# A new order of the work ahead of x1 in a hybrid decoder layer (NSA, gated DeltaNet, PEER)

## The chip, the cores and the metric

The kernel runs on the 8 NeuronCores of one Trainium2 chip. Each core computes 32 of the 256 tokens and needs nothing from the other cores. The metric is the device time of the slowest core in microseconds. The kernel before takes 269.22 us, the median of three runs (267.86 to 271.33).

## The reference

One layer over x of 256 tokens by 1024 columns, all in float32. First x1 = x + concat(o_a, o_b) @ w_out, where both parts start from the same h = rmsnorm(x) @ w_in:

```python
o_a = _nsa(...)    # 8 query heads in 2 groups: compressed, selected and window attention, each gated
o_b = _gdn(...)    # 4 heads of 128, chunks of 64
x = x + jnp.concatenate([o_a, o_b], axis=-1) @ w_out[l]
x = x + _peer(_rmsnorm(x, ffn_norm[l]), ...)
```

In the DeltaNet part, q, k and v (512 columns each) pass a causal convolution of four taps and silu; q and k are normalised per head; the output follows from a triangular system (I + A)^-1, with A from k k^T, beta and the decay of the gates. Its rows are then normalised and multiplied with silu(z). In the attention part, keys of the selected and the window branch are normalised and rotated, the compressed keys and values come from blocks of 32 tokens through a small two-layer network (w1, gelu, w2).

PEER multiplies the normalised x1 with a query matrix of 1024 by 2048, scores it against two sets of 128 subkeys, takes 16 of the pairs for each of 8 heads, and gathers 128 rows of u and 128 rows of v for each token, each row 1024 wide: gelu of the dot products weights the v rows.

## The kernel before, in words

Each core holds the transposed, scaled x of all 256 columns (HT, eight chunks of 128 rows; a core's own tokens are the last 32 columns, OWN0 to S) and computes whatever its 32 tokens need. All work is cut into **jobs**. A job is one group of matmuls into one of the eight PSUM banks, and what the other engines do with it. `job_list` writes the order by hand; job n uses bank n % 8, and TensorE waits in `begin` until job n - 8 has been evacuated. `full` waits for a job's matmuls, `evacuated` for the release of its bank. Every engine walks through the list in the same order (ScalarE and VectorE through TAKEN, which differs only in rcol and the first kv1), so an engine that waits in one job does nothing of the later ones.

The jobs, with their lines in tensor's program: ssq (sum of squares, L586), kv1 (columns for the compressed branch and the gates a and b, two halves of tokens, L615), k (two jobs of 256 columns each of DeltaNet keys, L607), v and v1 (its values: v(0) 256 columns at L607, v1(0) and v1(1) 128 columns each at L599), kx and kvv (keys and values of the attention branches, for each half of tokens, L615), own (attention queries, branch gates and z of the own tokens, L621), gq and gqt (DeltaNet queries and their transposes, L628, L635), gcol and gb (decays), kk (k k^T of both halves, L654).

The triangular inverse is the **chain**. It goes by levels in blocks: w32(1), p32(1) to w32(4), p32(4) (L681, L688; 32-wide blocks, 64 matmuls of 32x32 each), w5 and p5 (L696, L705), w6 and p6 (L713, L720), then r1, x, r0 (L729, L737 to L741, L746) and og (L753, L756), which gives the DeltaNet output of the own tokens. Each step needs the evacuation of the step before: VectorE for w32, p32, p5 and p6, ScalarE for w5, w6 and r0. `job_list` places fill jobs behind each step.

Fill jobs: h1, h1t, c2k, c2v, kct (the small network and the compressed keys' norm and rotation), kt and qt (transposes of rotated keys and query), s (four score blocks), sc (compressed scores), pt (transposes of the softmax), o (attention output of the four units), pct and oc (the compressed branch's output, added into OC), vtok (DeltaNet values to token order), kc, kq, lq (products for r1 and x, norm of q). ot(0) and y(0) multiply the attention half with w_out; ot(1) and y(1) the DeltaNet half, which needs the norm of og and silu(z). After y(1) VectorE has x1; then h2t, q, sk and the routing, and from there gathers of u and v rows until the end.

VectorE also does the two rotations of the keys (`rotate_keys`, behind w32(1) and p32(1)) and `windows`, the blocks for h1, behind p32(2). A value job's way is: TensorE, VectorE (scale, four convolution taps at L1082 and L1084), ScalarE (silu in place), and then vtok.

All weights live in one buffer W, which later holds the other loads in turn (w1 and the query matrix wq over k's and kv's space, w_out over own's) and at last the ring of gathered rows. SyncE's queue issues all loads; it issues the first fourteen without a wait, and the later ones after `full` of the last reader of their space:

```python
full(sp, "own")
sp.dma_start(flat(WOUT), dram["wout"]).then_inc(load_in["wout"], 16)
full(sp, "h1")
sp.dma_start(flat(WQ[1]), dram["wq"][1]).then_inc(wq_in[1], 16)
```

## Time and profile before

| what | us |
|---|---|
| median of the runs (lowest, highest) | 269.22 (267.86, 271.33) |
| profiled execution, its own time | 268.55 |
| its span, slowest core (core 0) | 266.7 |
| spans of the eight cores | 259.1 to 266.7 |
| start of w32(1) on core 0 | 55.03 |
| start of w5 | 98.46 |
| start of r1 | 114.02 |
| end of y(1), from which x1 follows | 134.14 |

The times count from the first instruction of a core. Busy time of TensorE counts matmuls whose ends are modelled, so at the lower granted clock the same work shows as more busy time. "PEclk" is the share of the 2.4 GHz that was granted. The value in square brackets behind a row of a timeline is the idle time ahead of it and what ended it; "issue" means that the profile shows nothing that the engine waited for.

### The profile page before, as it was taken

The numbers are of one execution on the slowest core, as the hardware profiler recorded it, in microseconds if no ns is written. First come the engines' busy times: TensorE is split into PE (matmuls) and PEld (weight loads), VectorE is DVE, ScalarE is ACT, GpSimd is POOL, SyncE is SP. The second block draws the span as 40 slices with busy tenths as digits, with TensorE's granted clock in tenths as the row PEclk, the third lists the DMA queues.
The fourth block names the chain that finished last, engine by engine and source line by source line (L and its number), as shares of the span: only waits on it lengthen the run. The fifth ranks groups of instructions, "written<-read, shape, count | busy, mean of one in ns | idle before, by whom it ended". The sixth has DMA issues, their size and how long they took to land.

```text
span 266.7 us, 4607 instructions; the slowest of 8 cores (259.1 to 266.7 us)
## 1 busy us (share of the span) xinstructions
PE 187.6 (70%) x1857; PEld 120.1 (45%) x1857; DVE 128.1 (48%) x409; ACT 43.1 (16%) x100; POOL 76.9 (29%) x93
## 2 busy tenths in 40 slices
PE   8899999996966994899897100000598649965863
PEld 8689989873734682798464100000111001222520
DVE  1403867965590745623218783100499679900000
ACT  3435152230010076310012100200000000000000
POOL 3000002210100022000007077775177747745000
PEclk9999999999895997555699855555555555579979
...
GB/s 191 333 349 343 328 354 323 334 251 315 167 305 167 2 267 318 332 349 2 0 2 9 25 197 274 324 336 345 317 336 318 332 338 314 340 323 329 315 271 51
DMA packets 13124, 67.51 MB, mean 253 GB/s; under 512 B 1584, under 2 KB 2608, under 8 KB 11440
## 3 DMA queue, kind: packets, MB, share of 16 engines
...
## 4 chain that ended last, share of the span: by engine, by line
PE 40%; POOL 13%; issue 12%; DVE 11%; another core or an unknown queue 10%; DMA 10%; ACT 3%; POOLq 0%; SPq 0%; DVEq 0%
POOL W L543 13%; PE PS L615 8%; PE PS L607 8%; DMA W<-in_v,E 7%; PE PS L599 3%; DMA E<-in_xt 2%; PE PS L836 2%; PE PS L621 2%; DVE E L1119 2%; PE PS L564 2%; DVE E L1084 1%; PE PS L854 1%; PE PS L628 1%; PE PS L820 1%
## 5 line engine op out<-in xcount | busy, mean ns | idle before, releaser
L890 PE MATMUL PS<-E 96*128 96x512 bf16 x64 | 32.5, 621 | 27.3 <-DVE E L1475 19.0
L1513 DVE SCALAR_TENSOR_TENSOR E<-W,PS 128x1024 f32<-128x1024 f32 x32 | 37.0, 1215 | 5.6 <-issue 4.3
L543 POOL DMA_INDIRECT W<-in_u,E x32 | 30.2, 945 | 22.5 <-issue 8.9
L543 POOL DMA_INDIRECT W<-in_v,E x32 | 30.0, 936 | 15.5 <-issue 12.4
L899 PE MATMUL PS<-W,E 128*32 128x256 f32 x256 | 23.4, 451 | 10.2 <-issue 5.1
L890 PEld LDWEIGHTS PS<-E 96*128 96x128 bf16 x64 | 4.6, 113 | 54.4 <-issue 42.5
L460 POOL TENSOR_TENSOR E<-E,MHALF 128x1 f32<-128x1 f32 (+4 forms) x8 | 6.6, 826 | 56.6 <-DVE E L1343 22.1
L615 PE MATMUL PS<-W,E 128*128 128x256 f32 (+1 forms) x96 | 22.1, 385 | 0.0
L607 PE MATMUL PS<-E,W 128*128 128x256 f32 x96 | 21.2, 379 | 0.0
L899 PEld LDWEIGHTS PS<-W,E 128*32 128x32 f32 x256 | 10.3, 124 | 23.7 <-issue 23.0
L615 PEld LDWEIGHTS PS<-W,E 128*128 128x128 f32 x96 | 17.9, 190 | 2.8 <-DMA W<-in_kv 0.3
L607 PEld LDWEIGHTS PS<-E,W 128*128 128x128 f32 x96 | 18.1, 190 | 2.4
L873 PE MATMUL PS<-C,E 128*32 128x16 f32 x64 | 1.7, 218 | 21.2 <-DVE E L1152 12.5
L1519 DVE TENSOR_TENSOR E<-X,PS 128x256 f32<-128x256 f32 x1 | 0.4, 421 | 30.6 <-PE PS L899 30.6
L479 POOL TENSOR_TENSOR E<-E,PR 128x256 f32<-128x256 f32 x2 | 1.4, 724 | 45.8 <-DVE E L1351 45.8
L1084 DVE SCALAR_TENSOR_TENSOR E<-E,PR 128x256 f32<-128x256 f32 (+1 forms) x36 | 13.1, 405 | 0.6
L1007 ACT ACTIVATE E<-PS 128x256 f32<-128x256 f32 (+5 forms) x23 | 8.4, 393 | 28.8 <-PE PS L564 20.0
L873 PEld LDWEIGHTS PS<-C,E 128*32 128x32 f32 x64 | 1.3, 148 | 21.6 <-issue 21.6
L1060 ACT ACTIVATE E<-E 128x8 f32<-128x8 f32 x4 | 0.8, 209 | 61.8 <-DVE E L1513 43.4
L1475 DVE COPY E<-PS 128x16 f32<-128x16 f32 x2 | 0.3, 175 | 19.9 <-remote 19.3
L564 PE MATMUL PS<-C,E 128*128 128x128 f32 (+2 forms) x39 | 7.8, 320 | 2.6 <-DVE E L1387 1.7
L599 PE MATMUL PS<-E,W 128*128 128x256 f32 x32 | 9.4, 458 | 0.0
(261 smaller groups left out, 280.1 us busy)
## 6 DMA issues: line engine op xcount, KB each, us to landing
...
```

Of the source, the lines that this page charges most:

```text
L460: g.tensor_tensor(a, a, half, ALU.pow).then_inc(signal, 1)
L543: g.indirect_dma_start(ring(n), None, dram["u" if n < OWN else "v"], bass.IndirectOffsetOnAxis(EROW[:, t:t + 1], 0)).then_inc(row_in[n % R ...
L564: last = nc.tensor.transpose(b[0:n, at:at + parts], a, IDENT[0:parts, 0:parts])
L599: last = mm(b[:, 0:S], GK[3][:, c, T * P:(T + 1) * P], HT[:, c], start=c == 0, stop=c == DC - 1)
L607: last = mm(b[:, i * S:(i + 1) * S], GK[n][:, c, i * P:(i + 1) * P], HT[:, c], start=c == 0, stop=c == DC - 1)
L615: last = mm(b[:, 0:hi - lo], HT[:, c, T * P:(T + 1) * P], KVW[n][:, c, lo:hi], start=c == 0, stop=c == DC - 1)
L621: last = mm(b[rows(j), 0:OWNW], HT[:, c, OWN0:S], OWNWT[:, c, j], start=c == 0, stop=c == DC - 1)
L890: last = mm(PS[:, k + i, :], SELX[0:PARTS * OWN, n % PAIRS], HB[0:PARTS * OWN, i * 512:(i + 1) * 512], start=True, stop=True)
L899: last = mm(PS[rows(j), 2 * BSLOTS, 0:YW], COEFZ[:, t], ring(n)[:, j * YW:(j + 1) * YW], start=t == 0, stop=t == OWN - 1)
L1007: release(A(dst, src, ACT.Copy), *job)
L1084: ins = v.scalar_tensor_tensor(out[:, i], src[:, i, j:j + n], w[:, k, j:j + 1], out[:, i], ALU.mult, ALU.add)
L1513: v.scalar_tensor_tensor(JUNK[t % 2], ring(t), 1.0, PS[:, k:k + 2, :].rearrange("p k n -> p (k n)"), ALU.mult, ALU.mult, accum_out=DOTS[:, ...
```

## The change

The list of jobs up to x1 is written anew. kk comes before any value projection, gq before the chain; the 256-wide v(0) and the two v1 jobs become four value jobs v(0) to v(3) of 128 columns, which stand with kvv(0) and kvv(1) behind steps of the chain. Transposes, scores and softmax move later, oc moves behind og. vtok takes two heads of both halves of tokens and not four heads of one half. `windows` moves from behind p32(2) to behind w32(3). The weights kx and kvv become two loads; the order of the first loads and the homes in W are new, the query matrix's second half is loaded in four parts, and SM, SQQ and GQT have other places in the scratch buffer E, which grows by 384 columns. The amount of computation is unchanged.

```diff
@@ job_list @@
-    jobs = [("ssq",), ("kv1", 0), ("rcol",), ("kv1", 1), ("k", 0), ("gcol",), ("gb", 0), ("gb", 1), ("k", 1), ("kx", 0), ("kvv", 0),
-            ("kk", 0), ("kk", 1), ("v", 0), ("kvct", 0), ("kvct", 1), ("kx", 1)]
+    jobs = [("ssq",), ("kv1", 0), ("rcol",), ("kv1", 1), ("k", 0), ("gcol",), ("gb", 0), ("gb", 1), ("k", 1), ("kx", 0),
+            ("kvct", 0), ("kvct", 1), ("kk", 0), ("kk", 1), ("kx", 1), ("gq",)]
 
     for step, fill in (
-            ([("w32", 1)], [("kvv", 1)]),
-            ([("p32", 1)], [("own",)]),
-            ([("w32", 2)], [("v1", 0)]),
-            ([("p32", 2)], [("gq",)]),
-            ([("w32", 3)], [("v1", 1)]),
-            ([("p32", 3)], [("qt",), ("gqt", 0), ("gqt", 1), ("h1",)]),
-            ([("w32", 4)], [("kt", 0), ("kt", 1), ("vtok", 0), ("vtok", 1)]),
-            ([("p32", 4)], [("h1t",), ("kc",), ("kq",), ("lq",)]),
-            ([("w5",)], [("s", 0), ("s", 1), ("c2k",), ("c2v",)]),
-            ([("p5",)], [("s", 2), ("s", 3), ("kct",)]),
-            ([("w6",)], [("pt", 0), ("pt", 1), ("sc",)]),
-            ([("p6",)], [("pt", 2), ("pt", 3)]),
-            ([("r1",)], [("o", 0), ("o", 1)]),
-            ([("x",)], [("o", 2), ("o", 3), ("pct",)]),
-            ([("r0",)], [("oc",)]),
-            ([("og",)], [("ot", 0), ("y", 0)])):
+            ([("w32", 1)], [("own",)]),
+            ([("p32", 1)], [("gqt", 0), ("gqt", 1), ("v", 0)]),
+            ([("w32", 2)], [("v", 1)]),
+            ([("p32", 2)], [("kt", 0), ("kt", 1), ("qt",), ("kq",), ("lq",)]),
+            ([("w32", 3)], [("kvv", 0)]),
+            ([("p32", 3)], [("h1",)]),
+            ([("w32", 4)], [("h1t",), ("s", 0), ("s", 1)]),
+            ([("p32", 4)], [("kvv", 1)]),
+            ([("w5",)], [("c2k",), ("c2v",), ("kc",), ("vtok", 0)]),
+            ([("p5",)], [("v", 2)]),
+            ([("w6",)], [("kct",), ("s", 2), ("s", 3)]),
+            ([("p6",)], [("v", 3)]),
+            ([("r1",)], [("sc",), ("pt", 0), ("pt", 1), ("o", 0)]),
+            ([("x",)], [("vtok", 1), ("pt", 2), ("pt", 3), ("o", 1)]),
+            ([("r0",)], [("pct",), ("o", 2), ("o", 3)]),
+            ([("og",)], [("oc",), ("ot", 0), ("y", 0)])):
         jobs += step + fill
...
-A0, B0 = 0, DC * 2 * GW
+Q0 = DC * 512
+B0 = Q0 + DC * GW
 C0 = B0 + DC * JJ * OWNW
-G0 = C0 + DC * 512
-E0 = G0 + DC * GW
 KV1W = 4 * DH + 2 * GH
-W_COLS = E0 + DC * KV1W
+K0 = C0 + DC * KV1W
+V0 = K0 + DC * 256
+W_COLS = V0 + DC * 768
 RING = W_COLS // D
...
-        GK = [W[:, A0 + i * DC * 256:A0 + (i + 1) * DC * 256].rearrange("p (c n) -> p c n", c=DC) for i in range(4)]
-        W1 = [W[:, at:at + 4096].rearrange("p (m n) -> p m n", m=16) for at in (A0, C0)]
+
+        def part(at, n):
+            return W[:, at:at + DC * n].rearrange("p (c n) -> p c n", c=DC)
+
+        GK = [part(at, 256) for at in (0, DC * 256, V0, V0 + DC * 256)]
+        GQW = part(Q0, GW)
+        W1 = [W[:, at:at + 4096].rearrange("p (m n) -> p m n", m=16) for at in (0, C0)]
         OWNWT = W[:, B0:C0].rearrange("p (c j n) -> p c j n", c=DC, j=JJ)
-        WOUT = W[:, B0:B0 + DC * D].rearrange("p (c n) -> p c n", c=DC)
-        KVW = [W[:, C0:G0].rearrange("p (c n) -> p c n", c=DC), W[:, E0:W_COLS].rearrange("p (c n) -> p c n", c=DC)]
-        GQW = W[:, G0:E0].rearrange("p (c n) -> p c n", c=DC)
-        WQ = [W[:, lo:lo + DC * D].rearrange("p (c n) -> p c n", c=DC) for lo in (A0, C0)]
+        WOUT = part(B0, D)
+        KVW = {"kv1": part(C0, KV1W), "kx": part(K0, 256), "kvv": part(V0 + DC * 512, 256)}
+        WQ = [part(at, D) for at in (0, K0)]
...
-        SM = [take(S, CV_AT + 4 * S + u * S) for u in range(4)]
+        SM = [take(S, NT * 4 * 2 * DH + u * S) for u in range(4)]
...
@@ the loads on SP @@
-            sp.dma_start(flat(KVW[1]), dram["kv1"]).then_inc(kv_in[1], 16)
+            sp.dma_start(flat(KVW["kv1"]), dram["kv1"]).then_inc(kv_in["kv1"], 16)
             sp.dma_start(C[:, 0:NFIRST], dram["consts"][:, 0:NFIRST]).then_inc(load_in["first"], 16)
+            sp.dma_start(flat(GK[0]), dram["gk"][0]).then_inc(gk_in[0], 16)
             sp.dma_start(PR, dram["params"]).then_inc(load_in["params"], 16)
-            for i in range(3):
-                sp.dma_start(flat(GK[i]), dram["gk"][i]).then_inc(gk_in[i], 16)
-            sp.dma_start(flat(KVW[0]), dram["kv0"]).then_inc(kv_in[0], 16)
+            sp.dma_start(flat(GK[1]), dram["gk"][1]).then_inc(gk_in[1], 16)
+            sp.dma_start(flat(KVW["kx"]), dram["kx"]).then_inc(kv_in["kx"], 16)
             sp.dma_start(C[:, NFIRST:], dram["consts"][:, NFIRST:]).then_inc(load_in["consts"], 16)
-            sp.dma_start(flat(GK[3]), dram["gk"][3]).then_inc(gk_in[3], 16)
+            sp.dma_start(flat(GQW), dram["gq"]).then_inc(load_in["gq"], 16)
             sp.dma_start(L, dram["local"]).then_inc(load_in["local"], 16)
             sp.dma_start(OWNWT.rearrange("p c j n -> p (c j n)"), dram["own"]).then_inc(load_in["own"], 16)
-            sp.dma_start(flat(GQW), dram["gq"]).then_inc(load_in["gq"], 16)
+            sp.dma_start(flat(GK[2]), dram["gk"][2]).then_inc(gk_in[2], 16)
+            sp.dma_start(flat(KVW["kvv"]), dram["kvv"]).then_inc(kv_in["kvv"], 16)
+            sp.dma_start(flat(GK[3]), dram["gk"][3]).then_inc(gk_in[3], 16)
 
             full(sp, "k", 1)
             sp.dma_start(flat(W1[0]), dram["w1"][0]).then_inc(w1_in[0], 16)
             sp.dma_start(X, dram["x"]).then_inc(load_in["x"], 16)
             sp.dma_start(FG, dram["fg"]).then_inc(load_in["fg"], 16)
             sp.dma_start(flat(SUBK), dram["subk"]).then_inc(load_in["subk"], 16)
-            full(sp, "kvv", 1)
+            full(sp, "kx", 1)
             sp.dma_start(flat(W1[1]), dram["w1"][1]).then_inc(w1_in[1], 16)
-
             full(sp, "own")
             sp.dma_start(flat(WOUT), dram["wout"]).then_inc(load_in["wout"], 16)
 
             full(sp, "h1")
-            sp.dma_start(flat(WQ[1]), dram["wq"][1]).then_inc(wq_in[1], 16)
-            full(sp, "v1", 1)
             sp.dma_start(flat(WQ[0]), dram["wq"][0]).then_inc(wq_in[0], 16)
+            for n, reader in enumerate((("h1",), ("v", 1), ("v", 3), ("kvv", 1))):
+                full(sp, *reader)
+                at = slice(n * 2 * D, (n + 1) * 2 * D)
+                sp.dma_start(flat(WQ[1])[:, at], dram["wq"][1][:, at]).then_inc(wq_in[1], 16)
 
...
@@ tensor @@
-                elif kind == "v1":
-                    pe.wait_ge(gk_in[3], 16)
+                elif kind == "v":
+                    pe.wait_ge(gk_in[2 + T // 2], 16)
                     for c in range(DC):
-                        last = mm(b[:, 0:S], GK[3][:, c, T * P:(T + 1) * P], HT[:, c], start=c == 0, stop=c == DC - 1)
-                    end(last)
-                elif kind in ("k", "v"):
-                    n = a[0] + (2 if kind == "v" else 0)
-                    pe.wait_ge(gk_in[n], 16)
+                        last = mm(b[:, 0:S], GK[2 + T // 2][:, c, T % 2 * P:(T % 2 + 1) * P], HT[:, c], start=c == 0, stop=c == DC - 1)
+                    end(last)
+                elif kind == "k":
+                    pe.wait_ge(gk_in[T], 16)
                     pe.wait_ge(s["ht_ready"], DC)
                     for i in range(2):
                         for c in range(DC):
-                            last = mm(b[:, i * S:(i + 1) * S], GK[n][:, c, i * P:(i + 1) * P], HT[:, c], start=c == 0, stop=c == DC - 1)
+                            last = mm(b[:, i * S:(i + 1) * S], GK[T][:, c, i * P:(i + 1) * P], HT[:, c], start=c == 0, stop=c == DC - 1)
                     end(last)
...
                 elif kind == "vtok":
-                    pe.wait_ge(s["silu_ready"], 5)
-                    transposes(b, [CV[:, 4 + h, T * P:(T + 1) * P] for h in range(GH)])
+                    pe.wait_ge(s["silu_ready"], 4 + 2 * T)
+                    transposes(b, [CV[:, 4 + 2 * T + i, t * P:(t + 1) * P] for i in range(2) for t in range(NT)])
                 elif kind == "w32":
...
@@ scalar @@
-                elif kind == "v1":
-                    act.wait_ge(s["conv_ready"], 4 + T)
-                    A(CV[:, 6 + T], CV[:, 6 + T], ACT.Silu).then_inc(s["silu_ready"], 1)
-                elif kind in ("k", "v"):
-                    if job != ("k", 0):
-                        silu(a[0] + (2 if kind == "v" else 0))
+                elif kind == "v":
+                    act.wait_ge(s["conv_ready"], 3 + T)
+                    A(CV[:, 4 + T], CV[:, 4 + T], ACT.Silu).then_inc(s["silu_ready"], 1)
+                elif kind == "k" and T == 1:
+                    silu(1)
...
-                    if kind == "gq":
+                    if kind == "h1":
...
                 elif kind == "vtok":
                     full(act, *job)
                     act.wait_ge(s["vscale_ready"], 1)
-                    for h in range(GH):
-                        ins = A(VB[:, T, h], b[:, h * P:(h + 1) * P], ACT.Copy, scale=vscale[:, T, h:h + 1])
+                    for n in range(4):
+                        h, t = 2 * T + n // 2, n % 2
+                        ins = A(VB[:, t, h], b[:, n * P:(n + 1) * P], ACT.Copy, scale=vscale[:, t, h:h + 1])
                     release(ins, *job)
                 elif kind == "own":
...
@@ vector @@
-                elif kind == "v1":
-                    full(dve, *job)
-                    qp = QP[:, 6 + T:7 + T]
+                elif kind == "v":
+                    full(dve, *job)
+                    qp = QP[:, 4 + T:5 + T]
                     release(v.tensor_tensor(qp[:, 0, CONV_K - 1:CONV_K - 1 + S], b[:, 0:S], RSTD, ALU.mult), *job)
                     evacuated(dve, *job)
-                    conv(CV[:, 6 + T:7 + T], qp, [10 + T], S).then_inc(s["conv_ready"], 1)
-                elif kind in ("k", "v"):
-                    n = a[0] + (2 if kind == "v" else 0)
+                    conv(CV[:, 4 + T:5 + T], qp, [8 + T], S).then_inc(s["conv_ready"], 1)
+                elif kind == "k":
                     full(dve, *job)
                     dve.wait_ge(s["qp_zero"], 1)
                     evacuated(dve, "rcol")
-                    qp = QP[:, 2 * n:2 * n + 2]
+                    qp = QP[:, 2 * T:2 * T + 2]
                     release(v.tensor_tensor(qp[:, :, CONV_K - 1:CONV_K - 1 + S], b.rearrange("p (b t) -> p b t", b=2),
                                             bc(RSTD, 1, [P, 2, S]), ALU.mult), *job)
                     evacuated(dve, *job)
                     dve.wait_ge(load_in["params"], 16)
-                    conv(CV[:, 2 * n:2 * n + 2], qp, [4 + 2 * n, 5 + 2 * n], S).then_inc(s["conv_ready"], 1)
+                    conv(CV[:, 2 * T:2 * T + 2], qp, [4 + 2 * T, 5 + 2 * T], S).then_inc(s["conv_ready"], 1)
...
                 if job in (("w32", 1), ("p32", 1)):
                     rotate_keys(0 if job[0] == "w32" else 1)
-                if job == ("p32", 2):
+                if job == ("w32", 3):
                     windows()
```

## Rows read from the trace of the kernel before

**Rows 1.** The page, core 0: busy time of the engines, and one group.

```profile
PE 187.6 (70%) x1857; PEld 120.1 (45%) x1857; DVE 128.1 (48%) x409; ACT 43.1 (16%) x100; POOL 76.9 (29%) x93
...
L607 PE MATMUL PS<-E,W 128*128 128x256 f32 x96 | 21.2, 379 | 0.0
```

**Rows 2.** The list of cores: span and mean granted clock.

```profile
core 0: 266.7 us, clock 0.763
core 1: 265.2 us, clock 0.753
```

**Rows 3.** Stretches of core 0: length, busy of engines (PE, PEld, DVE, ACT, POOL), PEclk, DMA.

```profile
8.46:41.84 33.38, 33.38 (x172) 29.13 (x173) 16.02 (x40) 12.48 (x21) 0.87 (x2) 1.00 1.03 340
...
55.03:72.57 17.54, 15.07 (x289) 10.65 (x289) 9.37 (x30) 2.81 (x6) 2.43 (x3) 0.90 0.71 247
72.57:98.46 25.89, 20.76 (x478) 15.46 (x478) 14.64 (x42) 4.93 (x18) 0.46 (x1) 0.87 0.55 173
98.46:107.86 9.40, 4.57 (x105) 3.05 (x98) 5.42 (x23) 5.95 (x13) 2.67 (x6) 0.76 0.97 313
107.86:114.02 6.16, 6.08 (x43) 5.52 (x43) 3.77 (x14) 2.80 (x9) 0.00 (x0) 0.50 1.05 332
114.02:126.28 12.26, 12.26 (x69) 11.55 (x68) 3.30 (x16) 1.35 (x5) 0.00 (x0) 0.50 0.44 178
126.28:134.14 7.86, 6.94 (x73) 3.68 (x73) 2.15 (x7) 0.56 (x2) 0.56 (x1) 0.72 0.00 0
134.14:266.66 132.52, 68.78 (x538) 23.48 (x536) 59.66 (x181) 5.88 (x16) 64.93 (x70) 0.67 0.78 256
```

**Rows 4.** Timeline of PE, core 0: start, us, operation, count, idle before.

```profile
65.35 2.34 PE L621 MATMUL PS<-W,E 128*32 128x262 f32 x18 [2.06 <-issue]
...
72.57 0.75 PE L688 MATMUL PS<-E 32*32 32x32 f32 x64
...
82.57 0.31 PE L681 MATMUL PS<-E 32*32 32x32 f32 x4 [5.02 <-issue]
...
82.81 5.43 PE L599 MATMUL PS<-E,W 128*128 128x256 f32 x16
...
113.06 1.11 PE L564 MATMUL PS<-C,E 128*128 128x128 f32 x4
```

**Rows 5.** The same timeline on core 1.

```profile
57.51 0.75 PE L681 MATMUL PS<-E 32*32 32x32 f32 x64
...
71.16 0.80 PE L688 MATMUL PS<-E 32*32 32x32 f32 x64
...
79.32 0.25 PE L681 MATMUL PS<-E 32*32 32x32 f32 x4 [3.13 <-issue]
...
128.86 1.93 PE L836 MATMUL PS<-W,E 128*32 128x256 f32 x32 [0.46 <-ACT E L1007]
```

**Rows 6.** DVE on core 0: kk, rotations, own, gqt, a value, og, oc.

```profile
42.93:52.07 9.14, 8.57 (x44) 1.00 0.95 329
59.59:63.88 4.29, 4.08 (x13) 1.00 0.87 299
68.23:71.57 3.34, 2.44 (x10) 0.85 0.49 157
91.39:94.74 3.35, 3.14 (x19) 1.00 0.01 2
72.67:75.00 2.33, 2.18 (x6) 1.00 0.78 239
126.40:128.94 2.54, 1.73 (x6) 0.50 0.00 0
125.37:125.84 0.47, 0.47 (x2) 0.50 0.00 0
```

**Rows 7.** Groups of ACT on core 0: a table load, the values' silu.

```profile
L1037 ACT ACT_TABLE_LOAD x1 | 1.3, 1283 | 0.0
...
L978 ACT ACTIVATE E<-E 128x256 f32<-128x256 f32 x2 | 0.8, 417 | 20.3 <-DVE E L1084 20.3
```

More of the change, by code:

```diff
@@ L228, in build @@
         PS = ctx.enter_context(nc.psum_tensor("PS", [P, BANKS, 512], F32))
-        E_COLS = 21920
+        E_COLS = 22304
         E = sb("E", E_COLS)
@@ L291, in build @@
         QC, EG, QD, DU = (take(GH * OWN).rearrange("p (h t) -> p h t", h=GH) for _ in range(4))
-        SQQ = take(GH * OWN, QP_AT + 4 * QPW).rearrange("p (h t) -> p h t", h=GH)
+        SQQ = take(GH * OWN).rearrange("p (h t) -> p h t", h=GH)
         HG = KR[:, 0].rearrange("p h d -> p (h d)")[:, 0:2 * 2 * 2 * NC16].rearrange("p (c k n) -> p c k n", c=2, k=2)
-        GQT, HS = (take(256, TMP2_AT + i * 256) for i in range(2))
+        GQT, HS = take(256), take(256, TMP2_AT)
         KC, KC2, KC3, KC4 = take(DH), take(2 * DH), take(DH), take(DH)
@@ L353, in build @@
         load_in = {n: sem(f"{n}_in") for n in loads}
-        xt_in, kv_in, w1_in, wq_in = ([sem(f"{n}_in{i}") for i in range(2)] for n in ("xt", "kv", "w1", "wq"))
+        xt_in, w1_in, wq_in = ([sem(f"{n}_in{i}") for i in range(2)] for n in ("xt", "w1", "wq"))
+        kv_in = {n: sem(f"{n}_in") for n in ("kv1", "kx", "kvv")}
         gk_in = [sem(f"gk_in{i}") for i in range(4)]
@@ L606, in run @@
                         for c in range(DC):
-                            last = mm(b[:, i * S:(i + 1) * S], GK[n][:, c, i * P:(i + 1) * P], HT[:, c], start=c == 0, stop=c == DC - 1)
+                            last = mm(b[:, i * S:(i + 1) * S], GK[T][:, c, i * P:(i + 1) * P], HT[:, c], start=c == 0, stop=c == DC - 1)
                     end(last)
                 elif kind in ("kx", "kvv", "kv1"):
-                    n = int(kind == "kv1")
-                    pe.wait_ge(kv_in[n], 16)
+                    pe.wait_ge(kv_in[kind], 16)
                     pe.wait_ge(s["ht_ready"], DC)
-                    lo, hi = {"kx": (0, 256), "kvv": (256, 512), "kv1": (0, KV1W)}[kind]
+                    n = KV1W if kind == "kv1" else 256
                     for c in range(DC):
-                        last = mm(b[:, 0:hi - lo], HT[:, c, T * P:(T + 1) * P], KVW[n][:, c, lo:hi], start=c == 0, stop=c == DC - 1)
+                        last = mm(b[:, 0:n], HT[:, c, T * P:(T + 1) * P], KVW[kind][:, c], start=c == 0, stop=c == DC - 1)
                     end(last)
@@ L749, in run @@
                     pe.wait_ge(s["rt_ready"], 1)
-                    for t in range(NT):
-                        evacuated(pe, "vtok", t)
+                    for i in range(2):
+                        evacuated(pe, "vtok", i)
                     for h in range(GH):
@@ L848, in run @@
                     evacuated(pe, "h2t")
-                    for i in (1, 0):
-                        pe.wait_ge(wq_in[i], 16)
+                    pe.wait_ge(wq_in[0], 16)
+                    pe.wait_ge(wq_in[1], 64)
                     for c in range(DC):
@@ L1567, in prepare @@
         "gk": np.stack([rows(w_in[:, qkv0 + GW + n * 256:qkv0 + GW + (n + 1) * 256]) for n in range(4)]),
-        "kv0": rows(np.concatenate([kvcols(2), kvcols(4), kvcols(3), kvcols(5)], 1)),
+        "kx": rows(np.concatenate([kvcols(2), kvcols(4)], 1)), "kvv": rows(np.concatenate([kvcols(3), kvcols(5)], 1)),
         "kv1": rows(np.concatenate([kvcols(0), kvcols(1), w_in[:, a0 + GH:a0 + 2 * GH], w_in[:, a0:a0 + GH]], 1)),
```

## The prediction

> **What bounds the kernel now.** I read the list of cores first, then the stretch table of the slowest core cut at the steps of the chain, then the timelines of TensorE (PE) on two cores, then VectorE (DVE) and ScalarE (ACT). Core 0 is the slowest, 266.7 us, core 1 close behind [rows 2]. PE is busy 70% of the span [rows 1]. The stretch table shows where the rest lies: from the first w32 step at 55.03 to x1 at 134.14 PE is busy 66 of 79 us, and the last 132.5 us, from x1 on, hold nothing that the change touches [rows 3]. So the change is worth what it moves x1, on the core that ends last.
>
> Two things cost time inside the 79 us. **Stalls in the middle of a job**: own stops for 2.06 us after 46 of 64 matmuls, w32(3) for 5.02 us after 60 of 64, with no semaphore between [rows 4]. Between the stops lie 508 matmuls and weight loads (18 matmuls of own, w32(2), v1(0), p32(2), gq, 60 of w32(3), each with its load). Core 1 stops at the same matmul for 3.13 us and not in own [rows 5]. I take this for late instruction pages, about 254 instructions each: the boundary before w32(3)'s falls in p32(2), near 72.9 on core 0 and 71.5 on core 1, and PE goes on 9.6 and 7.8 us later, while the weight loads run at 173 to 247 GB/s averaged over those stretches [rows 3]. The Trainium skill (Runtime: NRT & Kernel Launch, Instruction fetch mechanics) has fetches in blocks of 256 instructions and calls them mostly hidden; the trace agrees on the spacing and not on the hiding. By that rule the page terms below would be zero and the sum 1.1 us smaller. **The clock**: it is 0.87 to 0.90 while dense projections are dealt out and 0.50 from w6 to og [rows 3]; sixteen passes of v1(1) after the stall took 5.43 us [rows 4], against 3.5 (21.2 / 6) for as many in the L607 group [rows 1].
>
> **The change, part by part**, on core 0's time axis.
> *Loads.* The same bytes from the same queue. The new order asks for nothing before it had landed in the old one at like positions; I cost it at nothing from 8 to 50 us. Its cover is the loads' lead over PE; if a load is late by one 1 MB part, that costs some 3 us (1 MB at 340 GB/s [rows 3]). wq's second half comes in four parts, the last two after v(3), near 103: 2 MB there is 6 to 7 us, and q needs it at 136.
> *To w32(1).* kvv(0) and v(0) go, gq comes, and kk still waits for the keys' silu. DVE's work on kk takes 9.14 us [rows 6]; it can begin earlier by 0 to 3.5 us (the job ahead that goes); I take 1.3, since the silu ends only about 2 us before the old kk. It ends near 50.8, and nothing is left on PE ahead of w32(1), which starts at 50.9 and not at 55.03. Gain 4.1.
> *w32(1) to p32(2).* Now 17.54 us on core 0 with a page stall in it [rows 3], 13.65 on core 1 without [rows 5]. After the change DVE sets it. PE does w32(1) and own, 4.4 us, ACT's silu of z and the hand-over add 0.6 (estimate from the 0.42 of [rows 7]). Then DVE has in its queue, ahead of w32(2)'s evacuation: own 3.34, p32(1) and the second rotation 2.5 (4.29 less one rotation of 1.76), gqt with its convolution 3.35, v(0) 2.33, and the evacuation 0.4 [rows 6]: 5.0 + 12.0 = 17.0. PE has only v(0) and v(1), 6.9, and small jobs beside it, and idles about 4 us. p32(2) starts at 67.95, against 72.57. On core 1 it is at 70.4, against 71.16: where no page was late, the early start is spent here.
> *p32(2) to w5.* PE is the bound: p32 and w32 steps 5 x 0.7, kt to lq 1.85, kvv(0) and kvv(1) 2 x 3.5, h1 3.7, h1t and two s 1.05: 17.05. To this a late page. By the spacing of 254 the boundaries fall in p32(2), near the end of kvv(0), at h1's end, late in p32(4) and in p5. With core 1's 7.8 from boundary to use, the kvv(0) one costs 1.1 to 2.5; I take 1.1, and 1.6 for the half clock behind it (v1(1)'s 5.43 less 3.5 is 1.9). Sum 19.7, against 25.89 [rows 3]. w5 at 87.65.
> *w5 to w6.* w5, c2k, c2v, kc, vtok(0), p5 3.35 and v(2) 3.5: 6.85, against 9.40. The waits for the compressed keys' norm go: c2k to kct now has v(2) over it. w6 at 94.5.
> *w6 to r1.* ACT takes v(2)'s silu ahead of w6's evacuation. DVE needs 2.33 for v(2), ACT 0.42 for its silu [rows 6, 7] and 0.6 for w6 (estimate, twice the silu's columns), so p6 starts 3.55 us behind v(2) while PE has w6, kct and two s, 1.9. p6 1.0, v(3) 3.5: 8.0, against 6.16. r1 at 102.5.
> *r1 to the end of og.* The same order problem again: r1's copy and the softmax stand behind v(3)'s silu. 2.45 (DVE), silu 0.42, table load 1.28 [rows 7], and r1's copy, exp and pt's copy, together 0.9 (estimate, smaller tiles than the silu's 0.42 each): o(0) starts 5.05 us behind v(3). From there the old content at half clock: 12.26 less r1 1.7 and oc 0.7, plus eight transposes 2.2 (four took 1.11 [rows 4]): 12.1. Together 17.2, against 12.26. End of og at 119.7.
> The table load follows from the functions: exp and silu alternate three times now. The trace shows 1.283 us for one load [rows 7]. The Trainium skill (ScalarE: Activation LUTs, Table sets: the hidden batching unit) asks to batch calls by set, which speaks against this order; four more loads are 5.1 us of ACT by it. Only the one before sc's exp lies on the path; if silu's set held exp, the sum would be 1.28 smaller.
> *og to x1.* oc moves behind og. DVE runs og's norm chain, 2.54, and only then oc, 0.47 [rows 6], so ot(0) and y(0), which covered that chain, wait for it. y(0) starts 4.1 us behind og and not 0.86. 7.86 + 3.2 = 11.1, at the old clock. x1 at 130.8.
>
> **Sum.** Core 0: 130.8 against 134.14, a gain of 3.3, of which the old 5.02 stall is the larger part. Core 1 starts 2.5 later [rows 5], x1 at 133.3 against 130.79 there, 2.5 lost, and its span becomes 267.7. The other cores stalled like core 1, so core 1 and its like end last: 1.0 more than the 266.7 now. The profiled execution took 268.55; plus 1.0 is 269.6. The median of the runs shown is 0.67 above that execution: **270.3 us**. Over or under 2%, 5.4 us, is about what a measurement of this kernel can tell from no change.
>
> **The forecast's own case, 0.48**, 267 to 274: no page later than 7.8, half clock in the tail as now.
>
> **Rival 1, the clock holds, 0.15.** The projections keep PE dense until v(3), and the tail then runs at full clock. Half-clock work in the tail of the sum is 12.1 + 3.6 (y(0)), of which about half, 7.8, goes; with the 1.6 behind kvv(0) 9.4 in all: 261. For it: the narrow steps behind h1 lie in a stretch that had 0.87 in spite of the stall [rows 3]. Against: the 5 us hole behind v(3) comes just before the narrow steps, and after such holes the clock fell.
>
> **Rival 2, late pages in PE-bound places, slower, 0.20.** Place: kvv(0) and p5. If both pages take core 0's 9.6 us, the first costs 2.2 more than in the sum, the second comes at 93.5 where PE wants it at 90.4, 3.1 lost, and the v behind runs at half clock, 1.95: 7.2 in all, 277.5. It decides once pages cost 4.3 us more than in my sum (274.6). For it: with wout released right after own at 55 the loads up to it, 25 MB at 340 GB/s [rows 3], run without a gap to about 76, and wq's start at 82. Against: only core 0 showed 9.6.
>
> **Rival 3, both small costs absent, 0.17.** Page in time at kvv(0), no half clock there, no load before sc: 2.7 + 1.3 less, 266.3. That the loads' order does nothing on the early stretch belongs here too.
>
> **Numbers.** The range goes from rival 1 to rival 2, 262 to 277.5, since 0.35 lies in them. Faster by over 2% (under 263.8): most of rival 1, 0.15. Slower (over 274.6): rival 2 and the upper end of the main case, 0.22. Within: 0.63.
>
> **What would show it.** w32(1) near 51 on core 0; DVE without a gap from own's evacuation to w32(2)'s, PE idle 1 to 4 us before p32(2); a stop inside or next to kvv(0); p6 waiting on ACT; a hole of 3 us before o(0), behind a table load; y(0) starting 4 us after og. Wrong would be: w5 before 85 (pages or clock better), a clock above 0.7 between r1 and og, r1 before 99, or a wait on a weight load before 50.

## The result, and the profile after

The changed kernel takes **275.12 us**, the median of four runs (274.04 to 275.86), against 269.8 for the kernel before in the same comparison (267.86 to 271.33). The ratio is 1.0188 with a 95% interval of 1.0097 to 1.0279: slower, by an amount whose interval reaches from under 1% to nearly 3%. The forecast was 270.3, range 262 to 277.5. Executions of this kernel fall into a faster and a slower state; the medians in this document are over all of them, the ratios with their intervals over the faster ones alone. The profiled execution took 274.04 us, with these spans:

```profile
core 0: 270.2 us, clock 0.770
...
core 6: 272.2 us, clock 0.743
```

The slowest core is core 6 now, 272.2 against core 0's 266.7 [rows 2]. The next view is its stretch table, cut at the same steps as [rows 3], from w32(1) on: to p32(2), to w5, to w6, to r1, to the end of og, to x1, to the end. Columns: the stretch, its length, busy time of TensorE's matmuls (PE), weight loads (PEld), VectorE, ScalarE and GpSimd (instructions in brackets), granted clock, DMA share, GB/s.

```profile
52.70:69.86 17.16, 13.62 (x292) 10.00 (x293) 13.73 (x51) 1.47 (x5) 3.04 (x4) 1.00 1.03 343
69.86:90.20 20.34, 20.32 (x445) 16.53 (x446) 11.85 (x28) 6.11 (x15) 1.12 (x3) 0.83 0.64 224
90.20:102.34 12.14, 8.92 (x118) 7.24 (x117) 2.79 (x12) 5.07 (x11) 1.54 (x4) 0.86 0.94 287
102.34:110.58 8.24, 6.54 (x54) 5.59 (x54) 4.84 (x13) 4.67 (x8) 0.00 (x0) 1.00 0.40 158
110.58:127.05 16.47, 13.04 (x81) 12.28 (x79) 6.19 (x25) 4.80 (x14) 0.00 (x0) 0.64 0.33 128
127.05:138.60 11.55, 8.21 (x79) 4.69 (x75) 2.53 (x9) 0.55 (x2) 0.56 (x1) 0.63 0.00 0
138.60:272.20 133.60, 77.61 (x536) 20.29 (x536) 60.92 (x181) 5.88 (x16) 64.95 (x70) 0.59 0.77 254
```

The last stretch is as long as before (mean over the cores 132.8 after x1, 132.5 before), so the whole difference lies ahead of x1. One core is a poor witness here, because the start of w32(1) comes at about 50.7 on some cores and at 52.7 on others, in every execution and not always on the same ones. The table below therefore also has means over the eight cores, from the starts of the steps in TensorE's timelines; the forecast was made on core 0's axis.

| stretch | before, mean | after, mean | before, core 0 | forecast, core 0 | after, core 0 |
|---|---|---|---|---|---|
| start of w32(1) | 56.3 | 51.7 | 55.0 | 50.9 | 52.5 |
| w32(1) to p32(2) | 14.7 | 17.2 | 17.5 | 17.05 | 17.2 |
| p32(2) to w5 | 24.0 | 21.1 | 25.9 | 19.7 | 21.0 |
| w5 to w6 | 9.4 | 9.3 | 9.4 | 6.85 | 11.6 |
| w6 to r1 | 6.2 | 9.3 | 6.2 | 8.0 | 8.3 |
| r1 to the end of og | 12.3 | 16.4 | 12.3 | 17.2 | 16.5 |
| end of og to x1 | 8.0 | 11.5 | 7.9 | 11.1 | 11.5 |
| x1 | 130.8 | 136.4 | 134.1 | 130.8 | 138.5 |

On the mean the new order is 4.7 ahead at w32(1), 5.1 at w5 and 5.2 at w6 (95.1 to 89.9, 104.4 to 99.2), 2.1 at r1, and 5.6 behind at x1. The last three stretches, from w6 on, cost 10.8 us.

Where TensorE stands still, its timeline on core 6 shows (start, busy time, line, operation, count; in brackets the idle time ahead and what ended it; the rows at 93.38 and 96.82 are one job cut in two):

```profile
69.86 0.74 PE L695 MATMUL PS<-E 32*32 32x32 f32 x64 [3.05 <-issue]
...
93.38 0.22 PE L712 MATMUL PS<-E 32*32 32x32 f32 x2
96.82 0.21 PE L712 MATMUL PS<-E 32*32 32x32 f32 x1 [3.22 <-issue]
...
97.00 5.41 PE L608 MATMUL PS<-E,W 128*128 128x256 f32 x16
...
105.98 1.11 PE L727 MATMUL PS<-E 64*64 64x64 f32 x16 [1.70 <-issue]
107.03 3.72 PE L608 MATMUL PS<-E,W 128*128 128x256 f32 x16
...
115.68 1.09 PE L827 MATMUL PS<-E 128*128 128x64 f32 x4 [3.43 <-issue]
...
130.27 0.45 PE L573 MATMUL PS<-C,E 128*128 128x128 f32 x1 [2.42 <-issue]
131.17 3.64 PE L843 MATMUL PS<-W,E 128*32 128x256 f32 x32 [0.46 <-ACT E L1013]
```

Five holes: ahead of p32(2), inside p5 (no semaphore stands there), ahead of p6, ahead of o(0), and ahead of y(0). The first waits for VectorE, whose evacuation of w32(2) starts only 0.5 us before p32(2):

```profile
69.34 0.42 DVE L1307 TENSOR_TENSOR E<-PS,C 128x256 f32<-128x256 f32 x1
```

The 5.02 stop in w32(3) of [rows 4] is gone from all cores. v(2) at 97.00 runs for 5.41 us and v(3) at 107.03 for 3.72: the same sixteen matmuls, the first behind a hole of 3.2 us and at a mean granted clock of 0.68, the second at 1.00.

The holes before p6 and o(0) are told by ScalarE's timeline of the same core:

```profile
104.85 0.42 ACT L985 ACTIVATE E<-E 128x256 f32<-128x256 f32 x1 [6.06 <-DVE E L1091]
105.29 0.59 ACT L1013 ACTIVATE E<-PS 64x512 f32<-64x512 f32 x1
105.90 1.28 ACT L1044 ACT_TABLE_LOAD   x1
...
108.31 1.28 ACT L985 ACT_TABLE_LOAD   x1
113.19 0.42 ACT L985 ACTIVATE E<-E 128x256 f32<-128x256 f32 x1 [3.60 <-DVE E L1091]
113.52 0.26 ACT L982 ACTIVATE E<-PS 128x128 f32<-128x128 f32 x1
113.79 1.28 ACT L1051 ACT_TABLE_LOAD   x1
115.08 0.23 ACT L1051 ACTIVATE E<-E 128x32 f32<-128x32 f32 x1
```

w6 ends by 103.5, but its evacuation (L1013) starts at 105.29, right behind v(2)'s silu (L985), which waited for VectorE's convolution. r1's copy (L982) stands in the same way behind v(3)'s silu, and the softmax's exp behind a table load.

### The profile page after: what moved, and what is told of

Same layout as the page of the kernel before. It is cut to its first block, busy times and chain, and to the rows that moved or that the text cites. A ratio compares the mean times of both kernels' runs of the same rounds, so it can differ in the third digit from the quotient of the medians.

```text
span 272.2 us, 4616 instructions; the slowest of 8 cores (266.1 to 272.2 us)
## 1 busy us (share of the span) xinstructions
PE 195.9 (72%) x1857; PEld 116.8 (43%) x1857; DVE 129.8 (48%) x410; ACT 48.6 (18%) x105; POOL 77.1 (28%) x93
## 4 chain that ended last, share of the span: by engine, by line
PE 39%; DMA 32%; issue 11%; DVE 9%; POOL 8%; ACT 1%; SPq 0%; DVEq 0%
DMA W<-in_v,E 21%; POOL W L552 7%; DMA W<-in_u,E 7%; PE PS L608 6%; PE PS L622 6%; PE PS L615 5%; DMA W<-in_kv 4%; PE PS L843 2%; PE PS L573 2%; PE PS L628 1%; PE PS L861 1%; PE PS L782 1%; PE PS L827 1%; PE PS L688 1%; PE PS L695 1%
## 5 line engine op out<-in xcount | busy, mean ns | idle before, releaser
L906 PE MATMUL PS<-W,E 128*32 128x256 f32 x256 | 32.2, 589 | 22.5 <-DMA W<-in_v,E 22.5
L1519 DVE SCALAR_TENSOR_TENSOR E<-W,PS 128x1024 f32<-128x1024 f32 x32 | 38.1, 1219 | 8.4 <-DMA W<-in_u,E 6.8
L897 PE MATMUL PS<-E 96*128 96x512 bf16 x64 | 32.5, 621 | 12.0 <-DVE E L1519 10.5
L906 PEld LDWEIGHTS PS<-W,E 128*32 128x32 f32 x256 | 7.1, 134 | 47.8 <-issue 47.8
L622 PE MATMUL PS<-W,E 128*128 128x256 f32 (+1 forms) x96 | 23.9, 405 | 0.2 <-DMA W<-in_kv 0.2
L622 PEld LDWEIGHTS PS<-W,E 128*128 128x128 f32 x96 | 19.0, 202 | 3.5 <-DMA W<-in_kv 0.6
L608 PEld LDWEIGHTS PS<-E,W 128*128 128x128 f32 x64 | 12.9, 208 | 3.0 <-issue 0.9
L1013 ACT ACTIVATE E<-PS 128x256 f32<-128x256 f32 (+5 forms) x23 | 8.5, 395 | 28.0 <-PE PS L573 15.9
L615 PEld LDWEIGHTS PS<-E,W 128*128 128x128 f32 x64 | 12.1, 190 | 1.6
L573 PE MATMUL PS<-C,E 128*128 128x128 f32 (+2 forms) x39 | 8.0, 330 | 3.3 <-issue 2.4
L583 PE MATMUL PS<-ONES 128*128 128x128 f32 x40 | 8.0, 377 | 1.0 <-DVE EPSC L1487 1.0
## 6 DMA issues: line engine op xcount, KB each, us to landing
W<-in_wq SPq DMA_DIRECT2D x1, 4096.0 KB, 16.4
W<-in_kv SPq DMA_DIRECT2D x1, 1056.0 KB, 10.6
```

What stands on the lines that cost most here:

```text
L573: last = nc.tensor.transpose(b[0:n, at:at + parts], a, IDENT[0:parts, 0:parts])
L583: mm(b[:, 0:P], ONES, ONES, start=True, stop=True)
L608: last = mm(b[:, 0:S], GK[2 + T // 2][:, c, T % 2 * P:(T % 2 + 1) * P], HT[:, c], start=c == 0, stop=c == DC - 1)
L615: last = mm(b[:, i * S:(i + 1) * S], GK[T][:, c, i * P:(i + 1) * P], HT[:, c], start=c == 0, stop=c == DC - 1)
L622: last = mm(b[:, 0:n], HT[:, c, T * P:(T + 1) * P], KVW[kind][:, c], start=c == 0, stop=c == DC - 1)
L897: last = mm(PS[:, k + i, :], SELX[0:PARTS * OWN, n % PAIRS], HB[0:PARTS * OWN, i * 512:(i + 1) * 512], start=True, stop=True)
```

## The experiments

All runs are compared with the kernel before on the same chip. "x1" is the mean over the eight cores of the one profiled execution; for the changed kernel it is 136.4. The changed kernel's ratio is 1.0188 (1.0097 to 1.0279), so that a single edit's gain of 2 to 3 us is not clear of noise in the times alone; there the traces decide. Theory A: from w6 on the time went to the order of the side work on ScalarE and VectorE (the silus ahead of w6 and r1, oc behind og), and to the p5 page. Theory B: it went to the clock and to pages alone, and the order of the side work is hidden.

### oc back ahead of og

```diff
-            ([("r0",)], [("pct",), ("o", 2), ("o", 3)]),
-            ([("og",)], [("oc",), ("ot", 0), ("y", 0)])):
+            ([("r0",)], [("pct",), ("o", 2), ("o", 3), ("oc",)]),
+            ([("og",)], [("ot", 0), ("y", 0)])):
```

> The new order, but oc goes back ahead of og (behind o(3)); nothing else. Theory (the norm chain of og is uncovered because VectorE runs it before oc): from the end of og to x1 takes 8.2 us and not 11.5, y(0) starts 0.9 us behind og, x1 3.2 us earlier on every core, 271.9 us. Rival (y(0) must wait for something else, such as w_out or ScalarE): the stretch stays at 11.5 and the time at 275.

Measured: 272.44 us, 2.7 under the changed kernel, ratio 1.0082 (1.0046 to 1.0118); x1 132.9, 3.6 earlier. TensorE's timeline on core 0:

```profile
127.69 0.48 PE L573 MATMUL PS<-C,E 128*128 128x128 f32 x1
128.62 2.67 PE L843 MATMUL PS<-W,E 128*32 128x256 f32 x32 [0.46 <-ACT E L1013]
```

ot(0) (L573) follows og at once; the 2.42 us hole is gone, y(0) stands 0.9 behind og and not 4.1, and the end of og to x1 takes 7.5 on the mean and not 11.5. The trace shows this term of the sum, on the path in full.

### ScalarE takes the silus of v(2) and v(3) later

ScalarE walks through a list of its own, in which both stand behind pt(1).

```diff
+LATE = [("v", 2), ("v", 3)]
+ACT_TAKEN = [j for n in TAKEN if n not in LATE for j in ([n] + (LATE if n == ("pt", 1) else []))]
...
-            for job in TAKEN:
+            for job in ACT_TAKEN:
```

> The new order for all engines but ScalarE, which takes the silu of v(2) and v(3) only behind pt(1). Theory (those silus and the table switches around them hold up w6's copy and the softmax): p6 starts about 2 us behind w6's start and not 3.7, o(0) about 1.7 us earlier, and three table loads fewer (2 loads between h1t and x, then one); x1 3.4 us earlier, 271.7 us. Rival (VectorE is what they wait for, being in the value convolutions at the same time): the table loads go, but x1 moves by less than 1 us.

Measured: 270.33 us, 4.8 under the changed kernel, ratio 1.0021 (0.9985 to 1.0056); x1 131.4, 5.0 earlier, more than expected. p6 starts 1.9 behind w6 and not 3.7, w6 to r1 takes 6.5 and not 9.3, r1 to the end of og 13.9 and not 16.4. Of the 2.8 us from w6 to r1, 1.8 are the hole ahead of p6; the other 1.0 is the clock, which comes back with it: v(3) takes 3.7 us on all eight cores, where five of the changed kernel's needed 5 or more. The page stop in p5 stays, 1.2 to 2.8 us on five cores. ScalarE on core 1 (lines stand two further down than in the changed kernel):

```profile
102.62 0.59 ACT L1015 ACTIVATE E<-PS 64x512 f32<-64x512 f32 x1 [3.79 <-PE PS L722]
...
111.30 0.23 ACT L1053 ACTIVATE E<-E 128x32 f32<-128x32 f32 x1 [2.07 <-DVE E L1413]
...
112.10 1.28 ACT L987 ACT_TABLE_LOAD   x1
```

w6's evacuation waits for TensorE alone now (L722 is w6's line here), and from w6 on one table load is left, behind r1's copy and the exp. What is late next is the exp, for VectorE (2.07 us), which still does v(3)'s convolution first.

### Is it the order, or the table loads?

This run has the order of the last one at both places but keeps the alternation of functions: v(2)'s silu right behind w6's evacuation, v(3)'s right behind r1's copy.

```diff
+BEHIND = {("w6",): LATE[0], ("r1",): LATE[1]}
+ACT_TAKEN = [j for n in TAKEN if n not in LATE for j in ([n] + ([BEHIND[n]] if n in BEHIND else []))]
```

> The new order, ScalarE takes v(2)'s silu behind w6 and v(3)'s behind r1: the copies no longer wait for the silus, but exp and silu still alternate as often as in the new order (four table loads between h1t and x as there, where the kernel with both silus behind pt(1) has two). It separates order from table loads. Theory of loads on the path: p6 1.9 us behind w6 as there, but x still 5.8 us behind r1 and not 4.4, x1 2 to 3 us later than in that kernel, 273. Rival (the loads hide in waits): x 4.4 us behind r1, time within 1 us of 270.3.

Measured: 272.02 us, ratio 1.0107 (1.0 to 1.0213); x1 132.7. p6 is as early as in the last run (1.9 behind w6), but x starts 5.5 behind r1 and not 4.4 (5.9 in the changed kernel). ScalarE on core 7 (lines three further down):

```profile
109.62 0.28 ACT L985 ACTIVATE E<-PS 128x128 f32<-128x128 f32 x1 [1.62 <-PE PS L739]
109.92 1.28 ACT L988 ACT_TABLE_LOAD   x1
111.22 0.42 ACT L988 ACTIVATE E<-E 128x256 f32<-128x256 f32 x1
111.65 1.28 ACT L1054 ACT_TABLE_LOAD   x1
```

From r1's copy to exp, which follows at 112.94, ScalarE is never idle: two loads of 1.28 us and the silu between them. So w6 to r1 is a matter of order, and behind r1 the loads are on the path, though most of their time covers the 2.07 us that exp would wait for VectorE anyway: they cost 1.1 us at x and 1.3 at x1. The two medians differ by 1.7 us, but the intervals of the two ratios overlap. The changed kernel has one of these two loads in idle time, ahead of v(3)'s silu, so this price is not its own. The Trainium skill (ScalarE: Activation LUTs, Table sets: the hidden batching unit) asks to batch the calls by set. The trace agrees for the loads behind r1, and shows no price for the two behind w6 (w6 to r1 takes 6.5 us with them and without).

### wq's parts asked for later

The first wq load waits for v(2) and not for h1; the parts behind it in SyncE's queue follow.

```diff
-            full(sp, "h1")
+            full(sp, "v", 2)
             sp.dma_start(flat(WQ[0]), dram["wq"][0]).then_inc(wq_in[0], 16)
```

> The new order, but the loads of wq are issued only once v(2) has been computed, not after h1, so no weights load while TensorE works from w32(4) to p5. Theory (the stop inside p5, at recorded instruction 2236 of TensorE, is an instruction page that is late behind the load): the stop of 2.1 to 3.2 us on cores 0, 1, 5, 6 goes, v(2) no longer runs at half clock there, w5 to w6 falls from 10.7 to about 7.5 on those cores, slowest core 3 to 4 us earlier, 271.5 us. Rival (the stop does not depend on the load): it stays, and the time with it, 275; or wq comes too late for q, then q starts later than 2 us behind x1.

Measured: 272.74 us, 2.4 under the changed kernel, ratio 1.0114 (1.007 to 1.0158); x1 134.5, 2.0 earlier. The stretches from w5 to w6 and from w6 to r1 on core 6, columns as above:

```profile
88.57:95.60 7.03, 7.03 (x117) 5.96 (x116) 2.79 (x12) 5.08 (x11) 1.55 (x4) 1.00 0.00 0
95.60:105.50 9.90, 8.20 (x54) 6.75 (x54) 4.84 (x13) 4.67 (x8) 0.00 (x0) 0.83 0.96 353
```

With nothing loading (DMA share 0.00), TensorE does w5 to w6 without a gap in 7.0 us, on all eight cores, where the four stopping cores of the changed kernel need 9.6 to 12.4. In the four kernels of the new order that load wq behind h1 and keep the rest of the list (the changed one and the three of oc, the silus and the table loads) a stop of 0.4 us or more stands there on 16 of 32 cores; in the three that load it behind v(2) (this one and the two at the end) on none of 24. So the stop in p5 comes from the loads beside it.

The trace also shows what TensorE waits for. The DMA queues of the changed kernel's core 6 (packets, MB, share) carry weights alone from 86.4 to 94.3; from 94.3 to 96.8, where the stop ends, they hold one thing more:

```profile
q1 hardware_dynamic: 30, 0.98, 114.9%
q8 instruction: 1, 0.02, 2.5%
```

That packet of instructions has 16,384 bytes and lands at 95.62; TensorE goes on at 96.82, 1.2 us behind. Each of the 96 stops of 0.4 us or more that stand at such places, in all ten traces of this case, ends 1.1 to 1.6 us behind the landing of a packet like this one. So these are pages of instructions, and late.

Part of the gain is lost again at once: v(3) now takes 5.22 us behind the 1.70 us hole before p6, at a mean of 0.83 of the clock, where the changed kernel's core 6 had 3.72. The query matrix isn't late: q starts 2.0 behind x1 as before.

### gqt and the small products moved out of VectorE's way

w32(1) to p32(2) is bound by VectorE. Here gqt goes behind p32(3), kq and lq behind kvv(1).

```diff
-            ([("p32", 1)], [("gqt", 0), ("gqt", 1), ("v", 0)]),
+            ([("p32", 1)], [("v", 0)]),
-            ([("p32", 2)], [("kt", 0), ("kt", 1), ("qt",), ("kq",), ("lq",)]),
+            ([("p32", 2)], [("kt", 0), ("kt", 1), ("qt",)]),
-            ([("p32", 3)], [("h1",)]),
+            ([("p32", 3)], [("gqt", 0), ("gqt", 1), ("h1",)]),
-            ([("p32", 4)], [("kvv", 1)]),
+            ([("p32", 4)], [("kvv", 1), ("kq",), ("lq",)]),
```

> The new order, but gqt with its convolution moves from behind p32(1) to behind p32(3), and kq, lq behind kvv(1). Theory (VectorE sets the stretch from w32(1) to p32(2)): p32(2) starts 13.8 us behind w32(1) and not 17.1, and x1 comes 3.3 us earlier, 271.8 us. Rival (what is won there is lost to late instruction pages or to the clock behind it, since TensorE then issues the same instructions in less time while weights load): the first stretch shortens by 3.3, the one from p32(2) to w5 grows by as much, and the time stays within 1 us of 275.

Measured: **278.88 us, ratio 1.0317** (1.0264 to 1.037), the slowest of all; x1 139.6. My expectation fell. The stretch itself went as expected, 13.7 and not 17.2, but then TensorE stopped again and again. Timeline of core 3:

```profile
68.15 0.37 PE L695 MATMUL PS<-E 32*32 32x32 f32 x19 [0.63 <-issue]
...
76.91 0.57 PE L695 MATMUL PS<-E 32*32 32x32 f32 x43 [2.61 <-issue]
...
83.16 0.62 PE L688 MATMUL PS<-E 32*32 32x32 f32 x49 [1.50 <-issue]
...
91.54 5.43 PE L622 MATMUL PS<-W,E 128*128 128x256 f32 x13 [5.01 <-issue]
```

And the stretches between these stops:

```profile
68.15:76.85 8.70, 5.77 (x125) 4.68 (x125) 5.94 (x10) 1.60 (x5) 0.00 (x0) 1.00 0.99 337
76.85:83.10 6.25, 4.75 (x126) 3.28 (x125) 4.02 (x20) 1.22 (x4) 0.45 (x1) 1.00 0.38 146
83.10:91.50 8.40, 3.37 (x124) 2.65 (x125) 3.46 (x11) 3.82 (x8) 0.00 (x0) 0.89 0.96 315
91.50:103.20 11.70, 9.74 (x125) 8.19 (x124) 2.30 (x12) 3.42 (x9) 2.66 (x6) 0.78 0.96 309
```

Each holds 124 to 126 matmuls and 124 or 125 weight loads. With TensorE's few waits and branches in the trace counted too, the distance from stop to stop is 256 entries each time, give or take one. In the kernel before, the stops in own, w32(3) and p5 stand 512 and 768 entries apart, to within one; in every kernel stops stand at these same places of the count, whatever job is there. So a page is 256 instructions, and it arrived here 8.7, 6.3, 8.4 and 12 us behind the stop before. TensorE was busy for 5.8, 4.8 and 3.4 us of the first three, so it stood; the quickest arrival comes with the lowest DMA share, 0.38. The gain of 3.5 us went into pages, and more with it. The share alone doesn't set the arrival, though: on cores 3, 4 and 7 of the changed kernel the page of p5 was in time 7.1 us behind the boundary, beside loads at a share of 0.98 to 1.00, and core 6 waited 10.5 at the same share. What makes the difference between cores stays open.

### The same lever in the old order

In the kernel before, only the load of w_out is moved, behind v1(1); nothing of the new order.

```diff
-            full(sp, "own")
+            full(sp, "v1", 1)
             sp.dma_start(flat(WOUT), dram["wout"]).then_inc(load_in["wout"], 16)
```

> The kernel before, old order, with one edit: the load of w_out is issued behind v1(1) and not behind own. Theory (instruction pages arrive late while weights load): the stop at recorded instruction 1468 of TensorE, inside w32(3), 2.2 to 5.0 us on all eight cores before, goes or falls under 0.5 us, v1(1) runs at full clock, 3.6 us and not 5.4; x1 3.5 to 5 us earlier, about 265.5 us, less what a later wq costs: q must not start later than 2.1 us behind x1. Rival (the stop belongs to the dense narrow matmuls, not to the load): it stays, 269.7.

Measured: 267.87 us, ratio 0.9991 (0.9945 to 1.0038), where 265.5 us was expected. The mechanism is there, the time isn't. TensorE on core 6:

```profile
74.48 0.75 PE L681 MATMUL PS<-E 32*32 32x32 f32 x64
...
86.70 0.38 PE L688 MATMUL PS<-E 32*32 32x32 f32 x20
89.98 0.58 PE L688 MATMUL PS<-E 32*32 32x32 f32 x44 [2.90 <-issue]
```

w32(3) runs through its 64 matmuls on every core and w32(3) to p32(3) falls from 9.3 to 4.3 us; v1(1) behind it, which took 5.2 to 6.7 us on seven cores, takes 3.7 on all. But on seven cores a stop of 0.7 to 3.0 us stands in p32(4) now, two pages on, and on cores 1, 2, 4, 5 and 7 one of 1.2 to 3.8 us in p5 (0.9 to 2.2 on all eight before). In the profiled execution x1 is 4.8 earlier (126.0), but that execution is the quickest of its kernel's ten, 264.99 us. The runs together show no gain. How much of the difference is chance in the arrival of pages stays open.

### All three mends, and one more

The first version joins oc ahead of og, the late silus and the late wq. The second adds a list for VectorE too, in which v(3) stands behind sc:

```diff
+DVE_TAKEN = [j for n in TAKEN if n != ("v", 3) for j in ([n] + ([("v", 3)] if n == ("sc",) else []))]
```

> The new order with three edits together: oc ahead of og, the silus of v(2) and v(3) on ScalarE behind pt(1), and the loads of wq issued behind v(2). Theory (three separate costs, each on the path): the savings add up, 2.7 + 4.8 + 2.4 us from 275.1, so 265.2 us, 1.7% under the kernel before; on every core no stop in p5, p6 1.9 us behind w6, y(0) 0.9 us behind og. Rival (the savings overlap, or the clock takes them back): the sum falls short by more than 3 us, 268 or more.

> As the kernel with three edits, and VectorE takes v(3)'s convolution only behind sc, so that r1's product and the compressed softmax do not stand behind it. Theory (VectorE's order is what keeps the hole ahead of o(0)): x starts about 2 us earlier behind r1 (4.4 us with only ScalarE reordered), the time is 2 us under that of the three edits, 263. Rival (the hole only moves to vtok(1), which needs v(3)'s silu): r1 to og unchanged within 0.5 us, and so the time.

Measured: 264.77 us, ratio 0.9836 (0.9772 to 0.9901), and **263.3 us, ratio 0.9779** (0.9711 to 0.9847). x1 comes at 126.3 and 125.8. At x1 the first three mends alone brought 3.6, 5.0 and 2.0, together 10.6, and joined they bring 10.2; in the medians 2.7, 4.8 and 2.4, together 9.9, and joined 10.4. Adding up like this means that each lies on the path by itself. So Theory A holds; what Theory B gives to the clock is there too, but goes with the holes. VectorE's list brought half of what was expected of it: x starts 3.4 us behind r1 and not 4.5, r1 to the end of og is 1.0 shorter, x1 0.5 earlier, and the intervals of the two versions overlap. Stretches of the second version's slowest core, core 1, from w5, w6 and r1 on:

```profile
91.20:98.20 7.00, 7.00 (x118) 5.97 (x117) 2.79 (x12) 3.79 (x10) 0.84 (x2) 1.00 0.01 2
98.20:104.70 6.50, 6.50 (x55) 5.58 (x55) 4.84 (x13) 1.79 (x5) 0.00 (x0) 1.00 0.72 242
104.70:119.40 14.70, 13.47 (x83) 12.51 (x81) 6.58 (x27) 5.34 (x15) 0.00 (x0) 0.61 0.97 299
```

From w5 to r1 PE is busy all 13.5 us, at the full clock. The stretch from w32(1) to p32(2), which VectorE bounds, is as long as in the changed kernel, 17.2 on the mean. This version beats both kernels, the one before by 1.5 to 2.9%: the idea of the change was sound, and the place of oc, the order in which ScalarE takes two silus and the time of one load spoilt it.

## Why the prediction was right and wrong

The time fell inside the range, 4.8 us above the forecast, but outside the forecast's own case of 267 to 274: it lies where rival 2 was to decide, over 274.6. The forecast let core 1 end last, with x1 at 133.3; the latest x1 is core 6's 138.6, 5.3 later, and 0.8 of it comes back behind x1. The median lies 1.1 over the profiled execution and not 0.67. On core 0, which the sum was made for, x1 was to come 3.3 earlier than before and came 4.4 later.

**To w32(1): right in kind, and not a property of the core.** kk was 1.3 earlier by the forecast and is 2.2 earlier on the mean; w32(1) is 4.7 earlier, with 4.1 forecast. But I took core 0 for a core that starts early and core 1 for one 2.5 later. In the changed kernel core 0 starts at 52.5 and core 1 at 50.9: 1.6 late and 2.5 early. The spread belongs to the execution. That step misread one profile as a trait of its cores.

**w32(1) to p32(2): right.** 17.2 on core 0 against 17.05. VectorE's work from own to w32(2)'s evacuation has one gap of 0.7 us, and TensorE stands 3.05 us ahead of p32(2) on core 6. A lower clock followed that gap (0.58 over the next 8.1 us on core 6), which the sum had only for kvv(0).

**p32(2) to w5: the size right to 1.3, by luck, the place wrong.** I forecast a late page in kvv(0), 1.1, and half clock behind it, 1.6. No core stops in kvv(0). The 2.7 of these two terms stood in for a lower clock of another origin, which took more: 21.0 us on core 0 against the sum's 17.05 of work. On core 6 it comes behind the hole ahead of p32(2):

```profile
69.86:78.00 8.14, 8.14 (x158) 7.28 (x159) 6.62 (x15) 1.14 (x5) 0.56 (x1) 0.58 0.95 328
78.00:90.20 12.20, 12.19 (x288) 9.25 (x287) 5.24 (x14) 4.97 (x10) 0.57 (x2) 1.00 0.43 154
```

**w5 to w6: the step that failed.** The sum had 6.85 there, all of it TensorE's work, and took the page of p5 to be in time, on core 1's 7.8 us per page. That work is right: 7.0 wherever the page is in time. On core 6, however, the page's boundary in p32(4) falls at 86.3 and TensorE goes on at 96.82, 10.5 later, with the DMA engines at a share of 1.00:

```profile
85.87:96.82 10.95, 7.73 (x179) 6.59 (x177) 5.08 (x20) 6.16 (x16) 2.11 (x5) 1.00 1.00 334
```

Cores 0, 1, 5 and 6 stop there for 2.1 to 3.2 us, and on 0, 1 and 6 v(2) runs at the lower clock (on core 6 5.41 us against 3.72 for v(3), on core 1 6.72). This is one half of rival 2, at its place and its price: 3.1 for the page, 1.95 for the clock; measured on core 6 3.2 and 1.7. Together they cost core 0 4.7 us, and the four cores are the four longest. The rival's other half, kvv(0), did not come, and the time stayed below its 277.5. That it came at its price was in part luck, since half of the cores had the page in time. Against the rival I had held that only core 0 showed 9.6 us; but a page's time read in a stretch that loads at 173 to 247 GB/s [rows 3] says little of one that loads at 334.

The trace of before had a nearer row, which I had not used. Its core 0 stops inside p5 too (p5 is L705 there, kct's transpose L564):

```profile
103.04 0.21 PE L705 MATMUL PS<-E 32*32 32x32 f32 x2 [1.94 <-issue]
...
106.81 0.28 PE L564 MATMUL PS<-C,E 32*128 32x32 f32 x1 [1.70 <-DVE E L1387]
```

All eight cores had that stop, of 0.9 to 2.2 us, and w5 to w6 took 9.2 to 9.4 on each of them. So there the stop was free: behind it TensorE waited for VectorE's norm of the compressed keys anyway. The new order covers that wait with v(2), and so lays the stop bare. The sum took the wait away and did not ask what had stood in its shadow. The Trainium skill (Runtime: NRT & Kernel Launch, Instruction fetch mechanics) has instructions fetched in blocks of 16 KiB, 256 instructions, and the crossing mostly hidden. The trace agrees with both sizes (stops 256 entries apart to within one, packets of 16,384 bytes), and with the hiding only in part: beside weight loads the stop in p5 stood on 16 of 32 cores.

**w6 to r1: right mechanism, too small on the mean.** p6 waits for v(2)'s silu and starts 3.6 behind v(2)'s end, with 3.55 forecast (the three terms that the working names there add up to 3.35). Core 0 needed 8.3 (8.0 forecast). The mean of 9.3 holds 9.9 on the cores 2, 3, 4, 5 and 7, on which v(3) and not v(2) runs slow. On each core one of the two does, and the sum had neither.

**r1 to the end of og: right.** 16.5 on core 0, 17.2 forecast. o(0) starts 5.1 behind r1, which follows v(3), with 5.05 forecast, and behind the one table load that the sum put on the path. Six loads stand from h1t to x, h1t's two among them, where the old order had those two alone.

**og to x1: right.** y(0) starts 4.1 behind og, as forecast, and undoing the move gives the time back.

**Rivals 1 and 3** fell: the clock from r1 to og was 0.64, not full, and the load before sc's exp is there. The other half of rival 3 came true, the page in time at kvv(0), but the lower clock behind the hole ahead of p32(2) took more than it gave. Core 0 was 7.7 us behind its forecast at x1: 1.6 at the start, 1.4 up to w5, 4.7 up to w6, and nothing behind it.
